# Small matmuls of a chunked delta rule: order of the array's halves inside three groups

### Which function is being tuned?

```python
def rwkv7_step(state, inp):
    r_t, w_t, k_t, v_t, a_t, b_t = inp
    sa = jnp.einsum('bhij,bhj->bhi', state, a_t)
    state = state * w_t[:, :, None, :] + sa[..., None] * b_t[:, :, None, :] + v_t[..., None] * k_t[:, :, None, :]
    y = jnp.einsum('bhij,bhj->bhi', state, r_t)
    return state, y
...
state0 = jnp.zeros((b_, N_RWKV_HEADS, HEAD_DIM, HEAD_DIM), f32)
_, y = lax.scan(rwkv7_step, state0, (seq_first(r), seq_first(decay), seq_first(k), seq_first(v), seq_first(-kk), seq_first(kk * a)))
```

### What was edited?

In the masked products ("ba", "ka"), the triangle products ("l") and the first state product ("w"), the loop over `par` moves from the outside to the inside: both banks are taken first, and successive matmuls alternate between the upper and the lower half of the partitions that they read. In the masked and triangle products the columns alternated before (`cp`) and now change at every second matmul. Both banks' semaphores are now raised at the end of the group. In the state update the two terms of each output, which were issued one behind the other, are now issued for two heads in turn, so that successive matmuls alternate between the halves of the output's partitions. The number and the shapes of all instructions stay as they were.

```diff
--- before.py
+++ after.py
@@ -1992,29 +1992,31 @@
             return b
 
         def masked(name, src):
-            for par, p in enumerate(pps):
-                b = bank(name, par)
-                e.wait_ge(*pr_v.at("r"))
-                for m in range(4):
-                    for cp in range(2):
-                        r = e.matmul(b[pps[cp], 128 * m:128 * m + 128], src[p, m, cols[cp]],
+            bs = [bank(name, par) for par in range(2)]
+            e.wait_ge(*pr_v.at("r"))
+            for m in range(4):
+                for cp in range(2):
+                    for par, p in enumerate(pps):
+                        r = e.matmul(bs[par][pps[cp], 128 * m:128 * m + 128], src[p, m, cols[cp]],
                                      ar5[p, m, 2 * t + cp, :, :].rearrange("p s j -> p (s j)"), start=True, stop=True)
-                r.then_inc(*iv_pe.up((name, par, t)))
-                ps.back((name, par, t))
+                        if m == 3 and cp:
+                            r.then_inc(*iv_pe.up((name, par, t)))
+            ps.back((name, 0, t), (name, 1, t))
 
         for n in range(turns):
             lv = n // 2
             if n == 0:
                 masked("ba", BtT)
             if n == 1:
-                for par, p in enumerate(pps):
-                    b = bank("l", par)
-                    for m in range(4):
-                        for cp in range(2):
-                            r = e.matmul(b[pps[cp], 64 * m:64 * m + 64], ar5[p, m, 2 * t + cp, 0, :], BtT[p, m, cols[cp]],
+                bs = [bank("l", par) for par in range(2)]
+                for m in range(4):
+                    for cp in range(2):
+                        for par, p in enumerate(pps):
+                            r = e.matmul(bs[par][pps[cp], 64 * m:64 * m + 64], ar5[p, m, 2 * t + cp, 0, :], BtT[p, m, cols[cp]],
                                          start=True, stop=True)
-                    r.then_inc(*iv_pe.up(("l", par, t)))
-                    ps.back(("l", par, t))
+                            if m == 3 and cp:
+                                r.then_inc(*iv_pe.up(("l", par, t)))
+                ps.back(("l", 0, t), ("l", 1, t))
             if 2 <= n < 12 and n % 2 == 0:
                 e.wait_ge(*iv_g.at(("m", lv, t)))
                 for g in range(2):
@@ -2153,13 +2155,14 @@
             return b
         for c in (2 * t, 2 * t + 1):
             pp = pps[c % 2]
-            for par, p in enumerate(pps):
-                b = bank(("w", par), c)
-                e.wait_ge(*st_v.at(("state", c - 1)))
-                for m in range(4):
-                    r = e.matmul(b[:, 64 * m:64 * m + 64], ar5[p, m, c, :, :].rearrange("p s j -> p (s j)"), St[p, m, :],
-                                 start=True, stop=True)
-                r.then_inc(*st_pe.up(("w", par, c)))
+            bs = [bank(("w", par), c) for par in range(2)]
+            e.wait_ge(*st_v.at(("state", c - 1)))
+            for m in range(4):
+                for par, p in enumerate(pps):
+                    r = e.matmul(bs[par][:, 64 * m:64 * m + 64], ar5[p, m, c, :, :].rearrange("p s j -> p (s j)"),
+                                 St[p, m, :], start=True, stop=True)
+                    if m == 3:
+                        r.then_inc(*st_pe.up(("w", par, c)))
             ps.back((("w", 0), c), (("w", 1), c))
             yield
             b = bank("u", c)
@@ -2174,11 +2177,11 @@
             b = bank("bd", c)
             e.wait_ge(*iv_a.at(("kk", t)))
             e.wait_ge(*st_a.at(("u", c)))
-            for h in range(8):
-                hs = slice(64 * h, 64 * h + 64)
-                o = b[pps[h % 2], 64 * (h // 2):64 * (h // 2) + 64]
-                e.matmul(o, Kk[t % 2][pp, hs], Vk[pp, t, hs], start=True, stop=False)
-                r = e.matmul(o, Bk[t % 2][pp, hs], Us[c % 2][pp, hs], start=False, stop=True)
+            for m in range(4):
+                for x, u, last in ((Kk[t % 2], Vk[:, t, :], False), (Bk[t % 2], Us[c % 2], True)):
+                    for par in range(2):
+                        hs = slice(128 * m + 64 * par, 128 * m + 64 * par + 64)
+                        r = e.matmul(b[pps[par], 64 * m:64 * m + 64], x[pp, hs], u[pp, hs], start=not last, stop=last)
             r.then_inc(*st_pe.up(("bd", c)))
             b = bank("by", c)
             for h in range(8):
```

### Where does the old version spend its time?

The page is one execution under the profiler, slowest core; times in us unless marked ns, Lnnn a source line. Parts: engine busy times, 40 slices in busy tenths (PEclk is TensorE's granted clock), DMA queues, the critical chain, the costliest instruction groups (busy, mean ns, idle before and its releaser), DMA issues.

```text
span 1926.8 us, 27348 instructions
## 1 busy us (share of the span) xinstructions
PE 1851.0 (96%) x11475; PEld 1529.8 (79%) x11475; DVE 1028.7 (53%) x1440; ACT 648.9 (34%) x999; POOL 172.2 (9%) x190
## 2 busy tenths in 40 slices
PE   7999999999999999999999999999989899998978
PEld 7879868888888898889868888878867787776546
DVE  4467347444454564446336556654566655445653
ACT  4332442323334322232432332334346232333441
POOL 3101001000000010001001000000020211111330
PEclk9999999999999999999999999999999999999998
DMA  8323323333323324332333545423232211114111
GB/s 269 113 88 109 99 66 99 120 93 94 98 88 121 98 90 119 98 110 99 99 105 122 155 149 164 143 88 99 77 109 61 59 57 35 46 35 143 41 37 44
DMA packets 145257, 189.65 MB, mean 98 GB/s; under 512 B 7688, under 2 KB 94980, under 8 KB 144240
## 3 DMA queue, kind: packets, MB, share of 16 engines
q1 hardware_dynamic: 139088, 168.32, 28.0%
q0 software_dynamic: 3488, 10.07, 1.6%
q10 hardware_dynamic: 2560, 9.53, 1.3%
HBM read 181.58 MB, written 6.30 MB: 98 GB/s over the span
## 4 chain that ended last, share of the span: by engine, by line
PE 87%; DVE 6%; issue 2%; ACT 2%; DMA 1%; POOL 1%; POOLq 0%; ACTq 0%; DVEq 0%
PE ps L324 25%; PE ps L325 24%; PE ps L326 24%; PE ps L2039 2%; PE ps L932 1%; PE ps L908 1%; PE ps L2025 1%; DVE WL L308 1%; PE ps L1472 1%; PE ps L2000 1%; ACT WH L298 1%; DMA RAW<-ab_w_in 1%; PE ps L509 1%; PE ps L2160 1%; PE ps L1493 1%
## 5 line engine op out<-in xcount | busy, mean ns | idle before, releaser
L308 DVE TENSOR_TENSOR WL<-RAW,WH 128x1024 fp32r<-128x1024 f32 x289 | 356.6, 1247 | 526.2 <-ACT WH L298 525.5
L324 PE MATMUL ps<-XH,WH 128*128 128x512 f32 (+1 forms) x1416 | 525.5, 371 | 3.9 <-DVE XL L522 3.5
L326 PE MATMUL ps<-XH,WL 128*128 128x512 f32 (+1 forms) x1416 | 519.2, 367 | 0.0
L325 PE MATMUL ps<-XL,WH 128*128 128x512 f32 (+1 forms) x1416 | 519.2, 367 | 0.0
L298 ACT ACTIVATE WH<-RAW 128x1024 fp32r<-128x1024 f32 x289 | 301.6, 1057 | 609.8 <-PE ps L326 577.9
L324 PE MATMUL ps<-WH,XH 128*128 128x512 f32 x800 | 322.4, 403 | 11.8 <-issue 4.2
L325 PE MATMUL ps<-WL,XH 128*128 128x512 f32 x800 | 315.4, 394 | 0.0
L326 PE MATMUL ps<-WH,XL 128*128 128x512 f32 x800 | 314.9, 394 | 0.0
L324 PEld LDWEIGHTS ps<-XH,WH 128*128 128x128 f32 x1416 | 268.8, 190 | 55.5 <-issue 9.3
L326 PEld LDWEIGHTS ps<-XH,WL 128*128 128x128 f32 x1416 | 268.5, 190 | 43.8
L325 PEld LDWEIGHTS ps<-XL,WH 128*128 128x128 f32 x1416 | 268.9, 190 | 41.5 <-issue 0.5
(11 more groups left out here) (332 smaller groups left out, 1960.3 us busy)
## 6 DMA issues: line engine op xcount, KB each, us to landing
RAW<-ffn_w_up SPq DMA_DIRECT2D x176, 256.0 KB, 3.2
RAW<-ffn_w_down SPq DMA_DIRECT2D x44, 512.0 KB, 3.6
RAW<-w_in SPq DMA_DIRECT2D x33, 512.0 KB, 3.9
RAW<-xa_wkv SPq DMA_DIRECT2D x32, 512.0 KB, 4.0
RAW<-c_w_in SPq DMA_DIRECT2D x24, 512.0 KB, 3.7
LATE<-w_ada SPq DMA_DIRECT2D x24, 512.0 KB, 4.9
RAW<-xa_wq SPq DMA_DIRECT2D x16, 512.0 KB, 5.5
RAW<-xa_wo SPq DMA_DIRECT2D x16, 512.0 KB, 3.7
```

Of the source, the lines that this page charges most:

```text
L308: e.tensor_tensor(wl[:, :, 0:w], raw(i)[:, :, 0:w], wh[:, :, 0:w].bitcast(F), ALU.subtract).then_inc(*w_lo.up(i))
L324: e.matmul(o, lh, rh, start=start, stop=False)
L325: e.matmul(o, lh, rl, start=False, stop=False)
L326: return e.matmul(o, ll, rh, start=False, stop=stop)
```

### How fast was the old version?

| | us |
|---|---|
| median of 3 runs | 1930.52 (1925.89 to 1934.94) |
| the profiled execution | 1928.67 |
| its span in the profile | 1926.8 |
| TensorE busy | 1851.0 (96%) |
| VectorE busy | 1028.7 (53%) |
| ScalarE busy | 648.9 (34%) |
| GpSimd busy | 172.2 (9%) |
| line 2000, masked products, from 1508.3 to 1680.9 | 16.7 busy |
| line 2160, first state product, from 1564.2 to 1738.4 | 12.8 busy |

### Did it help?

Change in run time: -0.24%.

The changed kernel takes 1926.55 us (median of 20 runs, 1923.02 to 1929.58); the kernel before, in 20 runs beside it, 1932.23 us (1925.66 to 1936.79). The ratio is 0.9976, with a 95% interval of 0.9967 to 0.9985: a gain of about 4.6 us by the ratio (the two medians are 5.7 us apart, the means 4.8), clear of noise, where 11 us were forecast. The profiled execution spans 1925.6 us.

A forecast was written before the change was run, and what follows sets the result against it. The prediction took TensorE to bound the delta rule of the second block. Its savings summed to 12.7 us, less 2 us given back at borders, about 11 us of 1930.5: 1919.5 us, between 1911 and 1928.

The forecast's parts named there:

- That TensorE is the limit there and that its savings mostly reach the end: Second block's delta rule: TensorE busy 38.0 of 40 us, dense projection's matmuls fill waits, so savings should mostly shorten the kernel.
- The state update was to save 2.7 us by alternating columns: State update in the delta rule: from 61 ns each to about 40 ns, 0.33 us a group, 2.7 us over 8.
- The state product was to go from 96 to 48 ns each, saving 6.1 us: First state products: row halves overlap, 48 ns each in place of 96, 0.77 us a chunk, 6.1 us over 8.
- Masked products 3.1 us, triangle products 0.8 us: Masked products at about 38 ns in place of 50 save 3.1 us over 8 groups; triangle products perhaps 0.8 us.
- Two microseconds given back at the borders between stages: Stage borders: VectorE starts hardly earlier because both state product halves finish together; 2 us taken off for all such places.
- The strongest way to the other side: Row halves don't load side by side, state and masked products keep pace, VectorE starts late; near 1933 us, no separate chance.

### Why was the prediction wrong?

**The main cause.** The change saves about 9 us of TensorE's time where 12.7 were forecast: the update of the state saves 0.2 us and not 2.7, the first state product 3.9 and not 6.1. 2.2 us of the saving are waited for again, and a lower clock appears to take some 2 us more, which is inferred. In the trace the delta rule's stretch, with the cost of its half-clock intervals taken off, fell from 220.9 to 214.5 us, 6.5 us; the timed runs kept 4.6 us (ratio 0.9976, interval 0.9967 to 0.9985).

**That TensorE is the limit there and that its savings mostly reach the end: right for the length of the stretch, not for the time of the kernel.** With the state product alone alternating, its groups got 3.9 us shorter, the waits of TensorE in that stretch did not change, and the stretch got 4.4 us shorter net of the clock; the kernel's time did not get shorter.

**The state update was to save 2.7 us by alternating columns: the step that failed most, it saved 0.2 us.** The prediction divided 0.98 us by 16 and got 61 ns each. But every float32 matmul of the code is two instructions in the trace (the 16 masked products that the code issues in a group are 32 instructions there), so the update's 16 matmuls are 32 instructions, at 31 ns each: already the pace of the doubling's 64 products on the two diagonal quarters (2.01 us to the next group). Before the change the output's column half changed every four instructions, and that was enough: the update takes 0.98 us in both traces in the first chunk of each pair, and 0.99 in place of 1.04 in the second. When it was put in runs of sixteen on one quarter, it took 1.74 us, 54 ns each, and the kernel became slower (1936.4 against 1934.1 us, ratio 1.0019). The Trainium skill, page "TensorEngine Tiling (Array Packing)", section "Key Properties", says that different tiles of the array can load weights and multiply in parallel; the trace agrees, 54 ns on one quarter against 31 on two. The fault was one of counting: code matmuls for the update, trace instructions for the pace that it was to reach.

**The state product was to go from 96 to 48 ns each, saving 6.1 us: mis-sized.** It went to 65 ns (1.03 us for 16), and saved 8 times 0.49 = 3.9 us. Two halves of the rows with weights of all 128 columns overlap, but not fully.

**Masked products 3.1 us, triangle products 0.8 us: right in kind, a little small.** The masked products save 8 times 0.49 = 3.9 us; the triangle products went from 0.90 to 0.63 us for 32 instructions where all of them ran on, 4 times 0.27 = 1.1 us. Sum of all groups: 3.9 + 3.9 + 1.1 + 0.2 = about 9 us.

**Two microseconds given back at the borders between stages: right in size, wrong in its source.** The waits grew by 0.5, 0.5 and 1.2 us. The prediction laid this to the state product, whose halves now finish together, so that VectorE starts no earlier. That is so (1.21 us after the group's first start in both traces), but nothing waits for it. The run with that alone shows no growth (3.2 and 2.9 us, as before); the run with only the masked and triangle products alternating shows all of it (3.7, 3.4 and 1.2 us). The mechanism acts at the masked products: VectorE's chain of masking, norm and output addition begins 1.14 us after their first start before the change and 1.15 us with it, and it frees the banks for the correction products, which start 6.07 and 6.06 us after that same first start. With that output addition moved ahead of the masking, in the kernel before, both waits went from 2.9 and 3.2 us to nothing. The 1.2 us come in part from taking both banks of the triangle products together: before, half of that group ran ahead while the other half waited for its bank.

**The clock was not in the sum.** It has two levels, and a mean granted clock lower by 0.001 goes with 1.5 us more in the runs of one kernel. At a mean clock of 0.980 the changed kernel takes 1925.4 us and before 1931.9 to 1932.7 (two chips), 6.5 to 7.3 us apart, which agrees with the trace; the difference to the measured 4.6 us is what a lower clock would account for. It is plainest with the state product alone alternating: 4.4 us less work, a mean clock of 0.9771 against 0.9806, and no gain (1933.4 against 1932.0 us). With eight more instructions in each of those groups, so that they lasted as long as before, the mean clock was 0.9812 and the kernel took 1929.9 us. So the alternating order is not what lowers the clock, and the length of a wait does not decide it either: one of 3.27 us in code that is the same in both stands in a stretch of 16 us at a mean clock of 0.75 with the state product alone alternating, and of 1.00 with it padded. Why shorter groups go with a lower clock stays open. For the changed kernel itself the lower clock is inferred from its runs (mean 0.9791) against those of before on other occasions (0.9806 and 0.9794, the second hardly higher), so this last term, 2 us, is the least certain.

**The strongest way to the other side**, row halves that do not load side by side, did not come about: all groups that alternate rows got faster.

### What carries over to other kernels?

Before small matmuls are reordered, divide the time of a group by the instructions in the trace, not by those in the code, and compare the pace with the best group of the same shape: the update, which already changed quarter every four instructions, had almost nothing to gain. Then ask of each group which engine starts on its result: the state product's saving was kept and that of the masked products at the borders was not, in one and the same stretch. Where TensorE's clock is at half for part of the time, compare stretches with its cost taken off, and expect gains of some microseconds to be covered by it.

### What was not expected of the hardware?

- The pace of 64-row matmuls, 64 columns moving, per instruction at full clock, counted to the start of the next group: one quarter 54 to 67 ns (1.74 us for 32, 1.07 us for the 16 instructions of a group of correction products); two quarters 28 to 33 ns; all four in turn 20 ns (0.63 us for 32). With 128 moving columns: two quarters side by side 48 ns, all four 32 ns. With weights of 64 x 128: one row half 96 ns, two in turn 65 ns.
- Eight more instructions in each of eight groups made a kernel faster (1929.89 against 1933.41 us without them, on two chips whose runs of before were 1934.08 and 1931.97), with a mean clock of 0.9812 in place of 0.9771.
- The same wait of TensorE does not always cost the same clock. After one of 1.72 us before the last transposes of the delta rule the clock was at half for 6.8 us in the changed kernel and with the state product alone, and for 3.4 us in the padded kernel; after one of 1.32 us at the same place it stayed full before, and was at half for 3.4 us with the masked and triangle products alone. The timed runs of one kernel spread by 13 us (before, 1924.4 to 1937.5), the slower ones at a lower mean clock (0.985 to 0.977).
